# The second half of a feed-forward moved into the expert stage's stream of weight units, and two of eight expert slots summed by VectorE

### What is the reference?

```python
def peer_ffn(h, wq, keys, u_tab, v_tab):      # per token: 8 heads x top 16 = 128 slots
    ...                                       # scores, top-k -> idx, gate
    ug = jnp.take(u_tab, idx, axis=0)
    act = jax.nn.gelu(jnp.einsum('td,thkd->thk', xb, ug), approximate=False)
    vg = jnp.take(v_tab, idx, axis=0)
    return jnp.einsum('thk,thkd->td', gate * act, vg)

x = x + peer_ffn(...)
x = rmsnorm(x, norm_f_w)                      # end of the first block

def _swiglu(x, w_in, w_out):                  # w_in 1024 x 5632, w_out 2816 x 1024
    gate, up = jnp.split(x @ w_in, 2, axis=-1)
    return (jax.nn.silu(gate) * up) @ w_out

x = x + 0.5 * _swiglu(_rmsnorm(x, n1_g), ffn1_w_in, ffn1_w_out)   # start of the second block
```

### What was edited?

The first part: the units of the first feed-forward go on after its first half. The list of units is doubled, with the half as a new field, and the stages of the second half are gone. The products of the second half use two PSUM banks more (those of one tile's sum), the split weights have three places instead of two, and the raw weights have two places in the tiles and four after them. The second part: in tiles 2 and 3, slots 3 and 7 of every 8 are summed by VectorE (weight times v, added in the PSUM banks of the other tile) instead of by TensorE, with no diagonal from ScalarE; at a tile's end VectorE adds the two sums. The next stage gets one weight block of 128 rows ahead, where it had two.

```diff
+ON_VECTOR = (3, 7)
+RAW, PARTS = 2, 3
-RAW = 3
...
+UNITS_OF = [(0, n, 0, KD) for n in range(2 * KF)] + [(1, n, k, min(KD, KF - k)) for n in range(KD) for k in range(0, KF, KD)]
+UNITS1 = [(half, *unit) for half in range(2) for unit in UNITS_OF]
 IN_TILES = N_UNITS - 8
+PLACE = [j % RAW if j < IN_TILES else j % (2 * RAW) for j in range(2 * N_UNITS)]
...
 def ffn_bank(n):
+    if n >= N_BLOCKS and n % 4 >= 2:
+        return total[:, 0, n % 2, 0:HALF]
     return scores[:, 8 + 4 * (n % 2):10 + 4 * (n % 2)].rearrange("p a n -> p (a n)")
...
 def sum_slot(t, at):                       # TensorE
     b = at % GROUPS
+    if b in ON_VECTOR:
+        return
...
-for j in range(IN_TILES + 5, N_UNITS):
+for j in range(IN_TILES + 5, 2 * N_UNITS):
     ffn_unit(j)
...
+for j in range(IN_TILES + 7, 2 * N_UNITS): # ScalarE
+    high_unit(j)
+    m = j - N_UNITS - 4
+    if m >= 0 and m % 2 == 0 and m < 2 * KF:
+        silu_ffn(KF + m // 2)
...
+def add_slot(t, at):                       # VectorE
+    b, n = at % GROUPS, summed_by(t, at, True)
+    side = total[:, (t + 1) % 2].rearrange("p a n -> p (a n)")
+    dve.wait_ge(weights, t * SLOTS + at + 1)
+    if at == ON_VECTOR[0]:
+        dve.wait_ge(tile_out, t)
+        a.tensor_scalar(side, v[b], scale_[:, b:b + 1], None, ALU.mult).then_inc(used_v, 1)
+    else:
+        dve.wait_ge(used_v, 2 * BY_VECTOR + n - 1)
+        a.scalar_tensor_tensor(out=side, in0=v[b], scalar=scale_[:, b:b + 1], in1=side,
+                               op0=ALU.mult, op1=ALU.add).then_inc(used_v, 1)
+
+def store_both(t):
+    dve.wait_ge(used_v, 2 * BY_VECTOR + summed_by(t, SLOTS - 1, True))
+    of_tile = h_tok[:, t].rearrange("p (b d) -> p b d", b=2)
+    dve.wait_ge(tensor_out, t - 1)
+    a.tensor_tensor(of_tile, of_tile, total[:, (t + 1) % 2], ALU.add).then_inc(tile_out, 1)
...
 for at in range(SLOTS):                    # VectorE, tiles 2 and 3
     dot_slot(t, at)
+    if t == 3 and at == 0:
+        add_slot(2, SLOTS - 1)
+        store_both(2)
+    if (at - 2) % GROUPS in ON_VECTOR and at >= 2:
+        add_slot(t, at - 2)
...
+for j in range(IN_TILES + 7, 2 * N_UNITS): # VectorE, after the tiles
+    low_unit(j)
+    ...
+    for n, unit in enumerate(LAST_UNIT):
+        if n >= N_BLOCKS and unit == j - PARTS:
+            take_ffn(n)
...
-def second_half_ffn(nc, x, ready, x_parts, rstd, w_in, w_out, next_w, next_parts):
-    ...
-        gemm(nc, "ffn1_in", w_in, KD, [x_parts], 2 * KF, Swiglu(*a, silu, product, rstd[:, HALF:T]), None, ready, ahead, HALF, RING, True)
-    gemm(nc, "ffn1_out", w_out, KF, [Operand(*a)], KD, AddTo(x, 0.5), None, ahead, following, HALF, SLOT, True)
...
+mix = Ahead(x[:, 0:1, 0:P], *kept, io["w_in_2"], 1)
```

More of the change, by code:

```diff
@@ L189, in split, with gemm @@
         nc.gpsimd.tensor_tensor(self.lo, self.raw, self.hi.bitcast(F32), ALU.subtract).then_inc(self.parted, 1)
-def gemm(nc, tag, w, kt, operands, nblocks, evacuation, norm=None, early=None, following=None, width=T, slots=SLOT, written=False):
+def gemm(nc, tag, w, kt, operands, nblocks, evacuation, norm=None, early=None, following=None, width=T, slots=SLOT):
     with ExitStack() as ctx:
@@ L293, in products @@
                     pe.wait_ge(ev.free, 1)
-                elif not written:
-                    at_hand_for(i, b)
+                else:
+                    pe.wait_ge(parted, RING * i + b + 1)
+                    pe.wait_ge(ev.free, RING * i + b + 1)
                 operand = operands[b % len(operands)]
@@ L323, in _ @@
                     nc.tensor.matmul(total[:, :], norm.ones, norm.sq[:, 0], start=True, stop=True).then_inc(summed, 1)
[L324 to L331, removed]
+            with pe.Fori(1, rounds) as i:
+                for b in range(RING):
+                    products(i, b)
         @block.gpsimd
@@ L1890, with summed_by @@
 HEAD_HALVES = (slice(0, PH // 2), slice(PH // 2, PH))
-AHEAD_REST = 6
-RAW = 3
+RAW, PARTS = 2, 3
+ON_VECTOR = (3, 7)
+BY_VECTOR = len(ON_VECTOR)
+BY_TENSOR = GROUPS - BY_VECTOR
+def summed_by(t, at, vector):
+    mine = [b for b in range(GROUPS) if (b in ON_VECTOR) == vector]
+    if t < 2:
+        return 0 if vector else t * SLOTS + at + 1
+    whole = (t - 2) * ROUNDS + at // GROUPS
+    return (0 if vector else 2 * SLOTS) + whole * len(mine) + sum(b <= at % GROUPS for b in mine)
 ROUTED_FIRST, SCORE_AFTER = 5, 2
@@ L1916 @@
 LATE_NEXT = {"split": 76, "square": 77, "low": 79, "sum": 81, "root": 83, "invert": 85}
-UNITS1 = ([(0, n, 0, KD) for n in range(2 * KF)] + [(1, n, k, min(KD, KF - k)) for n in range(KD) for k in range(0, KF, KD)]
-          + [(0, 0, 0, AHEAD_REST)])
-N_UNITS = len(UNITS1) - 1
+UNITS_OF = [(0, n, 0, KD) for n in range(2 * KF)] + [(1, n, k, min(KD, KF - k)) for n in range(KD) for k in range(0, KF, KD)]
+N_UNITS, N_BLOCKS = len(UNITS_OF), 2 * KF + KD
+UNITS1 = [(half, *unit) for half in range(2) for unit in UNITS_OF]
 IN_TILES = N_UNITS - 8
+PLACE = [j % RAW if j < IN_TILES else j % (2 * RAW) for j in range(2 * N_UNITS)]
+PLACE_BEFORE = [max((i for i in range(j) if PLACE[i] == PLACE[j]), default=None) for j in range(2 * N_UNITS)]
+PLACE_TURN = [PLACE[:j + 1].count(PLACE[j]) for j in range(2 * N_UNITS)]
 UNIT_TICK = [30 + 15 * j // 4 + (2 if j >= 2 * KF else 0) for j in range(IN_TILES)]
@@ L1924, with experts @@
 LOW_AT = {tick - 2: (j,) for j, tick in enumerate(UNIT_TICK)}
-LAST_UNIT = [j for j, (table, _, first, count) in enumerate(UNITS1[:N_UNITS]) if first + count == (KF if table else KD)]
+LAST_UNIT = [j for j, (_, table, _, first, count) in enumerate(UNITS1) if first + count == (KF if table else KD)]
 TAKE_AT = {UNIT_TICK[j] + 2: (n,) for n, j in enumerate(LAST_UNIT) if j < IN_TILES and UNIT_TICK[j] + 2 < 2 * SLOTS}
 SILU_AT = {UNIT_TICK[2 * m] + 2: (m,) for m in range(KF)}
-TAKEN_LATE = [n for n in range(len(LAST_UNIT)) if (n,) not in TAKE_AT.values()]
-def experts(nc, w, x, weight, keys, consts, uv_tab, norm_after, ffn_in, ffn_out, ffn_weight, keep):
+TAKEN_LATE = [n for n in range(N_BLOCKS) if (n,) not in TAKE_AT.values()]
+def experts(nc, w, x, weight, keys, consts, uv_tab, norm_after, ffn_in, ffn_out, ffn_weight, next_w, kept):
     with ExitStack() as ctx:
@@ L1995, in experts @@
         ids = sb("expert_ids", 2, ID_SLOTS, dt=U32)
-        zero, back_rstd = uv_late[:, 2, 0, 0:P], uv_late[:, 2, 0, P:2 * P]
-        dot, act_, scale_ = (uv_late[:, 2, 0, 2 * P + j * ROUND:2 * P + (j + 1) * ROUND] for j in range(3))
-        f_raw = [f_raw_two[:, 0], f_raw_two[:, 1], uv_late[:, 2, 1].rearrange("p (k n) -> p k n", n=P)]
+        dot, act_, scale_ = sb("expert_dots", ROUND), sb("expert_acts", ROUND), sb("expert_weights", ROUND)
+        zero = sb("zero_weights", P)
+        f_raw = [rows[:, j].rearrange("p (k n) -> p k n", n=P) for rows in (uv_late[:, 2], uv_spare) for j in range(2)]
+        following = Ahead(f_rstd[:, 0:HALF].rearrange("p (k n) -> p k n", n=P), *kept, next_w, 1)
         diag = h2[:, 0:2].rearrange("p k t -> p (k t)").rearrange("p (b n) -> p b n", b=ROUND)
@@ L2022, in experts @@
         uv_in = [signal(f"uv_rows_in{b}") for b in range(GROUPS)]
-        dots, gelus, weights, diagonals, used, ids_out, tile_done, tile_out, zeroed, pace_p = map(signal, (
-            "dots_ready", "gelus_ready", "weights_ready", "diagonals_ready", "rows_used", "ids_laid_out",
+        dots, gelus, weights, diagonals, used, used_v, tensor_out, ids_out, tile_done, tile_out, zeroed, pace_p = map(signal, (
+            "dots_ready", "gelus_ready", "weights_ready", "diagonals_ready", "rows_used", "rows_used_by_vector", "tile_sum_of_tensor_out", "ids_laid_out",
             "tile_summed", "tile_stored", "zero_ready", "pace_pool"))
@@ L2027, in experts @@
             "back_turned", "back_added", "back_squared", "back_summed", "back_rooted", "back_scaled"))
-        f_in = [signal(f"ffn_half_weights{b}") for b in range(RAW)]
+        f_in = [signal(f"ffn_half_weights{b}") for b in range(2 * RAW)]
         f_x_rounded, f_x_parted, f_squared, f_summed, f_rooted, f_inverted = map(signal, (
@@ L2047, in unit_source @@
         def unit_source(j):
-            table, block, first, count = UNITS1[j]
+            _, table, block, first, count = UNITS1[j]
             rows = (ffn_in, ffn_out)[table][block * P:(block + 1) * P, first * P:(first + count) * P]
@@ L2069, in _ @@
             sp.wait_ge(scored, TT - 1)
[L2070 to L2073, removed]
+            for j in range(len(UNITS1)):
+                if j == IN_TILES + RAW:
+                    sp.wait_ge(used, GROUPS + summed_by(TT - 1, SLOTS - GROUPS, False))
+                if PLACE_BEFORE[j] is not None:
+                    sp.wait_ge(f_parted, PLACE_BEFORE[j] + 1)
+                sp.dma_start(f_raw[PLACE[j]][:, 0:UNITS1[j][4]], unit_source(j)).then_inc(f_in[PLACE[j]], 16)
+            sp.wait_ge(f_own, 3 * KF)
+            following.bring(sp)
         @block.gpsimd
@@ L2079, in _, with fetch, lay_ids @@
             halves = 2
-            per_half = ID_SLOTS // SLOTS_IN_GROUP
```

(117 more changed lines are left out.)

44 lines of the change are left out of this document (14 added, 30 removed).

### Where does the old version spend its time?

How to read it: one execution, slowest core, us unless ns; L and a number is a source line. 1 busy time by engine, 2 the same in 40 slices (tenths; PEclk the granted TensorE clock), 3 DMA queues, 4 the chain that set the end, 5 groups by cost and what they waited for, 6 DMA issues and landing times. The chain is left out here.

```text
span 3019.8 us, 44304 instructions
## 1 busy us (share of the span) xinstructions
PE 2691.5 (89%) x16052; PEld 1822.0 (60%) x16052; DVE 1895.8 (63%) x3722; ACT 1257.0 (42%) x2745; POOL 722.2 (24%) x654
## 2 busy tenths in 40 slices
PE   8979999878777778889899999898999999899998
PEld 6668868323233333345555555697866677678876
DVE  7966568666766766976666655565566744554432
ACT  5622232434434443555555554454335355322221
POOL 0221110444444435434334344100000000100000
PEclk9999999989998899999999999999999999999999
DMA  4120022999999999999999999654321112222231
GB/s 154 67 86 4 33 97 92 403 419 405 405 405 377 395 407 421 409 401 420 419 419 414 420 419 419 235 167 150 126 98 57 56 63 67 84 98 91 90 129 47
DMA packets 126708, 714.72 MB, mean 237 GB/s; under 512 B 14024, under 2 KB 16968, under 8 KB 58952
## 3 DMA queue, kind: packets, MB, share of 16 engines
q0 software_dynamic: 73728, 536.90, 43.2%
q1 hardware_dynamic: 51656, 173.37, 16.4%
q10 hardware_dynamic: 1152, 2.10, 0.2%
HBM read 707.07 MB, written 7.86 MB: 237 GB/s over the span
## 5 line engine op out<-in xcount | busy, mean ns | idle before, releaser
L2096 POOL DMA_INDIRECT uv_rows<-in_peer_uv,expert_ids x384 | 448.4, 1168 | 461.8 <-PE expert_total L2178 266.2
L2178 PE MATMUL expert_total<-uv_rows,h 128*128 128x512 f32 x768 | 360.5, 607 | 51.5 <-ACT h L2320 51.2
L2155 PE MATMUL expert_total<-uv_rows,h 128*128 128x512 f32 x768 | 355.3, 605 | 36.8 <-ACT h L2310 35.7
L2576 DVE CUSTOM_DVE_ANT_0 uv_rows<-uv_rows,h_tok 128x1024 f32<-128x1024 f32 x192 | 234.0, 1226 | 187.1 <-DMA uv_rows<-in_peer_uv,expert_ids 187.1
L2582 DVE CUSTOM_DVE_ANT_0 uv_rows<-uv_rows,h_tok 128x1024 f32<-128x1024 f32 x192 | 232.7, 1224 | 146.7 <-DMA uv_rows<-in_peer_uv,expert_ids 143.3
L2155 PEld LDWEIGHTS expert_total<-uv_rows,h 128*128 128x128 f32 x768 | 140.1, 190 | 249.0 <-issue 144.0
L2178 PEld LDWEIGHTS expert_total<-uv_rows,h 128*128 128x128 f32 x768 | 137.4, 191 | 236.2 <-issue 120.3
L397 DVE TENSOR_TENSOR ffn_in_w_lo<-ffn_in_w,ffn_in_w_hi 128x1024 fp32r<-128x1024 f32 x86 | 107.0, 1244 | 145.3 <-ACT ffn_in_w_hi L347 137.6
L2305 ACT ACTIVATE uv_rows<-uv_rows 128x1 f32<-128x1 f32 x256 | 51.8, 202 | 326.3 <-DVE uv_rows L2576 322.5
L2155 PE MATMUL expert_total<-uv_spare,h 128*128 128x512 f32 x128 | 90.0, 842 | 103.2 <-ACT h L2310 103.2
L2316 ACT ACTIVATE uv_rows<-uv_rows 128x1 f32<-128x1 f32 x256 | 51.6, 202 | 311.6 <-DVE uv_rows L2582 307.6
(11 more groups left out here) (573 smaller groups left out, 6730.0 us busy)
## 6 DMA issues: line engine op xcount, KB each, us to landing
ffn_in_w<-in_ffn_w_in SPq DMA_DIRECT2D x86, 512.0 KB, 3.5
mix_w<-in_w_in SPq DMA_DIRECT2D x39, 512.0 KB, 3.5
ffn_half_w<-in_ffn_w_in SPq DMA_DIRECT2D x30, 512.0 KB
ffn_out_w<-in_ffn_w_out SPq DMA_DIRECT2D x7, 1408.0 KB, 6.3
last_w<-in_ffn_w_out SPq DMA_DIRECT2D x7, 1408.0 KB, 6.3
w_in<-in_w_in SPq DMA_DIRECT2D x19, 512.0 KB, 3.5
wq_w<-in_peer_wq SPq DMA_DIRECT2D x15, 512.0 KB, 3.4
uv_rows<-in_ffn_w_in SPq DMA_DIRECT2D x14, 512.0 KB
```

The source lines that it names most:

```text
L2096: nc.gpsimd.indirect_dma_start(out=uv[first + j].rearrange("p a d -> p (a d)"), out_offset=None, in_=uv_tab, in_offset=bass.IndirectOffset ...
L2155: mm = nc.tensor.matmul(total[:, t % 2, half], diag[:, b], v[b][:, half * T:(half + 1) * T], start=False, stop=False)
L2178: mm = nc.tensor.matmul(total[:, t % 2, half], diag[:, b], v[b][:, half * T:(half + 1) * T], start=False, stop=False)
L2576: a.tensor_tensor_reduce(out=u[b], in0=u[b], in1=h_tok[:, t], scale=1.0, scalar=0.0, op0=ALU.mult, op1=ALU.add, accum_out=dot[:, b:b + 1]) ...
```

### What were the times without the change?

| what | value |
|---|---|
| median of 3 runs | 3020.64 us |
| the profiled execution | 3021.67 us |
| its span | 3019.8 us |
| PE, DVE, ACT, POOL busy over the span | 89%, 63%, 42%, 24% |
| 1500 to 1600 us (tiles 2 and 3): PE, DVE, ACT busy | 92.08, 63.69, 57.07 us |
| the same stretch: DMA share, rate | 1.01, 417 GB/s |
| 2000 to 2050 us (second half, own stages): PE, DVE, ACT busy | 47.51, 33.21, 27.92 us |
| the same stretch: DMA share, rate | 0.50, 167 GB/s |

### Did it help?

New time over old: 0.9938, so faster.

The changed kernel takes 3004.08 us (median of 6 runs, 2998.77 to 3008.38), against 3020.05 us for the kernel before (median of 6 runs, 3013.55 to 3030.09). The ratio is 0.9938, with a 95% interval of 0.9918 to 0.9959: faster by 0.4 to 0.8%.

What follows compares the result with a forecast made beforehand. Gathers were taken to bound tiles 2 and 3, TensorE the part after; about 26 us won, less 3, 1 and 1 us, leaves 21 to 24 us, so 2998 us, 2986 to 3013 in 8 of 10 cases.

Steps and rivals of the forecast that it cites:

- the tiles are bound by the gathers: Tiles 2 and 3: gathers set the pace at 412 GB/s, so taking a quarter of TensorE's slot sums shortens little.
- TensorE sets the end after the tiles: After the tiles: TensorE sets the end, its pace being 86 matmuls in 10 us when nothing is missing.
- the holes at the starts of the second half's two own stages: Near 1950 and from 2090 to 2120 us: 177 of 344 matmuls missing, or 20.6 us.
- the pauses at their blocks' starts: Between the stage starts, over some 80 us: blocks' starts wait for the banks, 7 us lost.
- four PSUM banks are part of the remedy for the pauses: Second half: one stream with four banks and three places of split weights gets back about 26 us.
- the additions cost about 3 us in the tiles: Around 1200 to 1300 us: 10 additions put 12 us into 9 us of VectorE's room; elsewhere they fit into waiting.
- The way to the other side: Tiles: additions delay dots, gather buffers come free later, all 78 us show, about 3073 us; slower by over 0.5%: 0.06.
- The 1 us for VectorE's addition at the last tile's end: End of the last tile: VectorE's addition there costs about 1 us, taken off the gain.
- The 1 us for the next stage's smaller start ahead: Stage after the feed-forward: its smaller start ahead costs about 1 us, taken off the gain.

### Why the prediction held in its range, and which step was off

The main cause of the measured outcome: one stream of weight units, with no stage boundary in it, shortens the way from the last tile's closing sum to the end of the feed-forward from 248.8 to 218.4 us. On this way, called the tail below, the pauses that TensorE made before are gone: from 2000 to 2050 us it runs 419 matmuls where it ran 377. VectorE's additions, the other part of the change, give about 8 us of that back. With the stream alone the kernel took 2995.86 us; with the additions alone 3028.68 us, where the kernel before took 3020.71 us beside both. The two effects, -24.9 and +8.0 us, add up to -16.9; the change measured 16.0 us less (3020.05 to 3004.08). The forecast was 2998 us. That the time came within some 6 us of it is in part luck: in the traces the tail gave 4 us more than was forecast and tile 2 cost 5 us more, and the two errors nearly cancel.

- That the tiles are bound by the gathers, so that taking sums from TensorE brings little: right. TensorE's busy time fell from 92.08 to 81.27 us of 1500 to 1600 us, and tile 3 took 360.1 us against 359.9. With additions in tile 3 alone, and with none, the tail was the same within 1 us (218.4 and 217.8), and the kernels took 2992.68 and 2995.86 us.
- That TensorE sets the end after the tiles, and that two losses are to be had back, the holes at the starts of the second half's two own stages (four stretches of 10 us with about half the matmuls or fewer) and the pauses at their blocks' starts, about 26 us of 27.6 counted: right in mechanism, a little small in size, 30.4 us in the trace. Counted at the pace of the kernel after (419 matmuls in 50 us), the holes miss 176 matmuls (167 for 343) or 21 us, and 2000 to 2080 us misses 70 (599 for 669) or 8.4 us, where the forecast put 7. Together they are 29.4 us, so not most but all of it came back. By the medians, the three kernels with the stream and without additions in the first half of tile 2 gained 24.9 to 28.0 us.
- That four PSUM banks are part of the remedy for the pauses: the trace has them end with VectorE taking a product out of a bank, so they are waits for banks, but the number of banks is not what changed. The own stages of the kernel before had four as well. With two banks in the stream the tail was 6.8 us longer than with four, and still 23.6 us shorter than before; that 6.8 is near the 7 us forecast for the pauses is chance. The forecast's 7 us are a deep loss over 80 us in the old stages; the 6.8 us are a small one, some 8 matmuls in 20 us, over about 140 us of the stream.
- That the additions cost about 3 us in the tiles: this step failed. Tile 2 took 7.8 us longer in the trace, and the additions alone cost 8.0 us by the medians (ratio 1.0033, interval 1.0019 to 1.0047). The step compared the additions with VectorE's free time in one stretch of 100 us, as if work that fits into the sum of the idle time costs nothing. It was also priced a little low, 1.22 us for each addition where 1.285 was measured. In the trace the dots stand behind the additions in VectorE's order, and GpSimd's next gather now waits for VectorE's addition to free its buffer (60.3 us from 1200 to 1400 us), well before VectorE is full: from 1210 to 1400 us it was busy for 170.06 of 190 us, and the gathers ran at 399 GB/s, where they ran at 408. That rate accounts for some 4 us; the rest of the 7.8 is not traced. What is shown by runs is the place: tile 2 took 369.7 to 372.8 us in the three kernels with additions in its first half and 361.9 to 363.7 us in the four without. With the additions moved out of that half, tile 2 took 362.6 us, and the kernel 2992.93 us.
- A shortage at the turn from tile 2 to tile 3 was not in the forecast at all. TensorE's opening product waits 2.43 us for VectorE to add the two sums, and the gathers fall to 393 GB/s from 1540 to 1600 us (415 before): 22 GB/s for 60 us, some 3 us of gathering at 420 GB/s. The kernels without this adding at the turn show 415 to 416 GB/s there, those with it 384 to 393. But no cost of it shows in the time: the kernel with the additions moved out of the first half of tile 2 has the shortage too, and took 2992.93 us.
- The way to the other side, that the additions delay the dots and the gather buffers come free later, so that all of their 78 us show: it fits the trace, at a tenth of its price, 8 us. In tile 3, where VectorE does not route, the same additions cost nothing.
- The 1 us for VectorE's addition at the last tile's end: 0.6 us, by the tails with and without it (218.4 and 217.8 us).
- The 1 us for the next stage's smaller start ahead: not resolved. All that follows the tail took 849.5 us before and 850.7 us after, but between 848.8 and 855.9 us in the four other kernels that were run with the smaller start.

Open: the changed kernel's profile ends tile 1 4.6 us later than the one before, where the order of the work is the same. Five other kernels, with the same order there, ended tile 1 between 1194.9 and 1201.5 us, so this is not traced to either part of the change. Why the stream's blocks start without waits, where those of the own stages waited at as many banks, was not tested apart. That the routing is what makes the first half of tile 2 tight is read from VectorE's busy time; the runs show the half of the tile, not the routing by itself.

### What carries over to other kernels?

Stages that follow each other with the same operations are worth joining when the busiest engine shows fewer instructions per microsecond at their seams and at each block's start: count instructions against full pace, and the gap is an estimate of the gain (29.4 us missing here, 30.4 us won). Relieving an engine in a stretch that a transfer bounds brought nothing here, and the engine that takes the work over can now be the one that frees the transfer's buffers. Idle time in sum is no sure room for it; look at whether the new work stands ahead of what the transfer waits for.

### What did the runs show of the hardware?

The granted clock of TensorE fell when it was given less to do: in 1500 to 1600 us from 1.00 to 0.93, with 81.27 instead of 92.08 us busy. From 1600 to 1800 us it was 0.90 to 0.95 in the kernels with additions there and 1.00 in those without. The clock has the levels 2.4 and 1.2 GHz, so 0.93 is a mean of stretches at both. The slot sums show the two levels: their median is 592 ns in both kernels and the longest 1222 ns, but the mean is 636 ns where it was 605 (uv_rows group, 1240 to 1930 us). Part of the relief was spent on this. Tile 3 took 360.1 us at the lower clock and 359.9 us before, so there it cost nothing.

VectorE's addition with PSUM as one input and as output took 1285 ns for 1024 columns, beside 1221 ns for the subtraction of the same width in SBUF (1240 to 1930 us).

The gathers held 419 to 420 GB/s at a DMA share of 1.01 and 1.02 in every kernel from 1400 to 1540 us, whatever summed the slots. The Trainium skill, DMA: Bandwidth & Descriptors, section Where 436 GB/s comes from, puts the ceiling of the ports into SBUF at 435 GB/s; the trace stays 3 to 4% under it, and no stretch of 30 us or more that was read here shows more than 423 GB/s.
